# Slot lists loaded in the mixing stage, filler products ahead of the first expert, and four weight chunks issued without a wait

## Chip, core and metric

The kernel runs on one core of one Trainium2 chip (trn2). The metric is device microseconds of one execution, from the first to the last instruction with what the launch adds around it; a lower number is better. The number quoted for a kernel is the median of its runs.

## What is computed

The reference is one step of a decoder layer over 1024 prompt tokens and 8 x 4 sample tokens of width 1024, all in float32:

```python
mod = silu(c) @ w_ada + b_ada                       # sh1, sc1, g1, sh2, sc2, g2
h = rmsnorm(x, norm1) * (1 + sc1) + sh1
q, f, i, g, v = split(h @ w_in)
o_a, S = hgrn2_mix(q, f, i, g, lb, hgrn_norm, S0)   # recurrent heads
o_b, hist = pool_mix(v, hist, start, w_pool, pool_scale)
x = x + g1 * (concat(o_a, o_b) @ w_out)
h2 = rmsnorm(x, norm2) * (1 + sc2) + sh2
x = x + g2 * moe(h2, ...)                           # top 4 of 32 experts, d_ff 1024
y = rmsnorm(x, final_norm)
```

`moe` picks four experts for each token, multiplies the token's row with the expert's 1024 x 2048 gate and up weights, applies the clamped SwiGLU, multiplies with the 1024 x 1024 down weights and adds the result, weighted by the router, into the token's row.

## The kernel before, in words

The program has two functions that run one after the other, each a block of five engine programs: `mixing` (line 94) and `experts` (line 1517 on). Each block ends when all five engine programs have come to its end; then the semaphores of `mixing` are cleared and all engines meet in a barrier (lines 85 and 86, called at the end of `mixing`). Only then does an engine program of `experts` begin. Line 98 is the line under which the profile books the end of the block of `mixing`.

**The end of mixing.** For each tile of 128 tokens GpSimd (POOL) scatters, by four indirect DMAs (line 1378), one 12-byte entry for each token and chosen expert (row, target row, weight) into the DRAM list `slots`, grouped by expert. The semaphore `listed` counts their landings, 64 a tile, and POOL's program ends with a wait for `64 * (TILES + 1)`. VectorE (DVE) meanwhile works out the item table (which expert, how many rows); SyncE (SP) stores it to DRAM at line 341, waits until it has landed, and then for all other stores. ScalarE (ACT) ends with the stores of the pooling history (lines 896 and 898) and a wait for them (line 899).

**The start of experts.** The work is a list of items: up to 128 rows of one expert, with a tail of up to 64 rows more. One item needs 12 MB of the expert's weights, as 12 chunks of 1 MB, `raw[0..11]`: chunks 0 to 7 are gate and up weights, 8 to 11 down weights. For the first item:

- chunks 0 to 3 are already in the space of `w_out`; `mixing` loaded them while it was still running.
- SP loads the table (line 1650) and the expert biases `b_gu` (line 1652, two DMAs), then waits for `xg` and `xg_t`, the gathered rows (lines 1663 and 1664), and only then issues chunks 4 to 11 (line 1661). Later items' chunks are issued as each buffer comes free.
- ACT issues three DMAs for the slot lists of the first item, `idx` and twice `idx_u` (lines 2067 and 2069), before its first product of work.
- POOL waits for `idx`, gathers the 128 rows `xg` from DRAM by an indirect DMA (line 1753), waits for `idx_u`, gathers the tail rows `xg_t` (line 1739), and goes on to the lists of the next item.
- TensorE (PE) waits for `xg`, transposes it in eight products (line 1809), then reads the table and takes its branches (a chain of register reads and branches on PE's own sequencer), and begins the first item with the bias products (line 1878), which wait for `sel`, for `xlo` of both halves and for `bgu`.
- Weights are split into a high and a low part of float32r: ACT writes `hi` (line 2007), DVE the rest `lo` (line 2099), in 24 grains an item over a ring of eight buffers. PE takes three products a grain for each half (lines 1885, 1886 and 1888).
- The biases are split in the same way: ACT writes `bgu` (line 2074), DVE subtracts (line 2193), then selects the expert (`sel`, line 2152), and splits the transposed rows (`xlo`, line 2103, after ACT's line 2011). All four stand on DVE's queue in this order, as `split_lo(0, 0..1)`, `bgu`, `select`, `rows_lo`, `split_lo(0, 2..)`.

After the first item the loop is the same for every item: PE's products, ACT's and DVE's splits, SP's reloads, POOL's gathers. PE's three variants of an item (no tail, 32 rows, 64 rows) are separate code behind branches (lines 1612 and 1615 are where the variants join again).

Of the kernel before, what the change touches and what calls it, by code (L numbers as in the profile page):

```python
# [24 lines left out]
I32 = mybir.dt.int32  # L25
# [5 lines left out]
P = 128  # L31
D = 1024
KT = D // P
# [6 lines left out]
NB, TS = 8, 4  # L40
NS = NB * TS
TILES = NTOK // P
# [13 lines left out]
TAIL = max(TAILS)  # L56
# [37 lines left out]
def mixing(nc, a, scratch, out, keep):  # L94


    s = Signals(nc, "mix")
    with ExitStack() as ctx:
        def sb(name, shape, dt=F32):
            return ctx.enter_context(nc.sbuf_tensor(name, shape, dt))  # L100
# [37 lines left out]
        f, q, k, lf, b, eb, kend, dk = (sb(n, [P, HW]) for n in ("f", "q", "k", "lf", "b", "eb", "kend", "dk"))  # L138
# [521 lines left out]
        def _(act):  # L660
# [235 lines left out]
            act.dma_start(out["H_p"][0, 0], x[P - HIST:P, HW:D]).then_inc(s["vrow_out"], 16)  # L896
            for j in range(NB):
                act.dma_start(out["H_s"][0, j, HIST - TS:HIST, :], x[j * TS:(j + 1) * TS, 0:HW]).then_inc(s["vrow_out"], 16)
            act.wait_ge(s["vrow_out"], 16 + 16 * NB)

        @block.vector
        def _(dve):
# [614 lines left out]
def experts(nc, a, scratch, out, keep):  # L1517

    s = Signals(nc, "moe")
# [4 lines left out]
    DN = KT // 2  # L1524
    with ExitStack() as ctx:
        def sb(name, shape, dt=F32):
            return ctx.enter_context(nc.sbuf_tensor(name, shape, dt))

        def ps(name):
            return ctx.enter_context(nc.psum_tensor(name, [P, 512], F32))  # L1530
# [5 lines left out]
        identm = keep["ident"]  # L1536
        bgu = sb("bgu", [P, 2 * FF], F32R)
        eye = sb("eye", [P, E])
        sel = sb("sel", [P, P], F32R)
        idx = sb("idx", [P, 3], I32)  # L1540
        spark = sb("spark", [1, 2])
        nxt = sb("nxt", [P, 3], I32)
        now = sb("now", [P, 3], I32)
        idx_t = sb("idx_t", [P, 3], I32)
        nxt_t = sb("nxt_t", [P, 3], I32)
        idx_u = sb("idx_u", [P, 3], I32)
        nxt_u = sb("nxt_u", [P, 3], I32)
        now_u = sb("now_u", [P, 3], I32)
        now_t = sb("now_t", [P, 3], I32)
# [10 lines left out]
        pg = [[ps(f"pg{u}{b}") for b in range(2)] for u in range(2)]  # L1560
# [88 lines left out]
        def _(sp):  # L1649
# [6 lines left out]
            def load(e, c):  # L1656
                if c < KT:
                    dst, src = raw[c][:, :, :].rearrange("p u n -> p (u n)"), gu_view[bass.ds(e, 1), c].rearrange("o p n -> (o p) n")
                else:
                    dst, src = raw[c][:, :, :], dn_view[bass.ds(e, 1), :, 2 * (c - KT):2 * (c - KT) + 2, :].rearrange("o p k n -> (o p) k n")  # L1660
                sp.dma_start(dst, src).then_inc(s[f"raw{c}"], 16)

            sp.wait_ge(s["xg"], 16)
            sp.wait_ge(s["xg_t"], 16)
            for c in range(KT // 2, KT + DN):
                if c == KT + DN - 1:
                    sp.wait_ge(s["bgu"], 1)
                load(0, c)
# [55 lines left out]
        def _(pool):  # L1724
# [13 lines left out]
            def gather_tail():  # L1738
                pool.indirect_dma_start(xg_t[:, :], None, scratch["h2"][:, :],
                                        bass.IndirectOffsetOnAxis(ap=idx_u[0:TAIL, 0:1], axis=0)).then_inc(s["xg_t"], 16)  # L1740

            def rotate(item):
# [6 lines left out]
                pool.wait_ge(s["nxt"], item + 1)  # L1749
                load_slots(item + 1)  # L1750

            pool.wait_ge(s["first_idx"], 16)
            pool.indirect_dma_start(xg[:, :], None, scratch["h2"][:, :],
                                    bass.IndirectOffsetOnAxis(ap=idx[:, 0:1], axis=0)).then_inc(s["xg"], 16)
            pool.wait_ge(s["first_idx_u"], 16 * (P // TAIL))
            gather_tail()
            for g in range(P // TAILS[0]):
                pool.dma_start(idx_t[g * TAILS[0]:(g + 1) * TAILS[0], :], scratch["slots"][P:P + TAILS[0], :]).then_inc(s["first_idx_t"], 16)
# [43 lines left out]
        def _(pe):  # L1802
            def transpose_rows(item, half, bank=pt[1]):
                if half == 0:
                    pe.wait_ge(s["xg"], item * 16 + 16)
                elif bank is pt[1]:
                    pe.wait_ge(s["xlo"], item * 2 + 1)
                for c in range(4):
                    last = pe.transpose(bank[:, c * P:(c + 1) * P], xg[:, (half * 4 + c) * P:(half * 4 + c + 1) * P], identm[:, :])
                last.then_inc(s["x_ps"], 1)  # L1810
# [138 lines left out]
            def foot(i):  # L1949
# [3 lines left out]
                for n in range(2):  # L1953
# [4 lines left out]
                            last.then_inc(s["used"], 1)  # L1958
                    last.then_inc(s[f"y_mm{n}"], 1)

            for half in range(2):
                transpose_rows(0, half, pt[1 - half])
            pe.wait_ge(s["bgu"], 1)
            pe.wait_ge(s["table"], 16)
            per_class(pe, item, head, foot)
# [36 lines left out]
        def _(act):  # L2002
# [61 lines left out]
            act.wait_ge(s["spark"], 1)  # L2064
            act.sem_inc(s["y0"], 1)
            act.sem_inc(s["y_t"], 1)
            act.dma_start(idx[:, :], scratch["slots"][0:P, :]).then_inc(s["first_idx"], 16)
            for g in range(P // TAIL):
                act.dma_start(idx_u[g * TAIL:(g + 1) * TAIL, :], scratch["slots"][P:P + TAIL, :]).then_inc(s["first_idx_u"], 16)
            for q in range(2):  # L2070
                split_hi(0, q)
            act.wait_ge(s["b_in"], 32)
# [183 lines left out]
def build(nc, a, out):  # L2256
    def dram(name, shape, dt=F32):
        return nc.dram_tensor(name, shape, dt, kind="Internal").ap()

    scratch = {  # L2260
        "mod": dram("mod", (NC, MODS * D)),
        "x1": dram("x1_rows", (NT, D)),
        "h2": dram("h2_rows", (NT, D)),
        "slots": dram("slots", (SLOTS, 3), I32),
        "table": dram("item_table", (ITEMS + 2, 3), I32),
        "acc": dram("moe_rows", (ROWS, D)),
    }
    with ExitStack() as ctx:
        keep = {
            "pdense": ctx.enter_context(nc.sbuf_tensor("pdense", [P, TILES + 1, E], F32)),  # L2270
            "ident": ctx.enter_context(nc.sbuf_tensor("ident", [P, P], F32)),
            "w_out": ctx.enter_context(nc.sbuf_tensor("w_out", [P, KT, D], F32)),
        }
        mixing(nc, a, scratch, out, keep)
        experts(nc, a, scratch, out, keep)
# [22 lines left out]
```

## Time and profile before

| what | value |
|---|---|
| median of 3 runs | 2290.75 us (2287.56 to 2292.14) |
| the profiled execution | 2288.41 us |
| its span, first to last instruction | 2286.6 us |
| mean granted TensorE clock, share of full speed | 0.967 |
| PE busy | 2132.7 us (93%) |
| end of the barrier between `mixing` and `experts` | 707.1 us into the span |

The span begins with the program's first instruction, and all times below are microseconds from there. A granted clock of 1.00 is the TensorE's 2.4 GHz, 0.50 is 1.2 GHz. Engines with a q behind their name (SPq, POOLq, PEldq) are the sequencers: waits, branches, and DMA issues, which are not counted as busy. "DMA to landing" is the time from a DMA's issue until its last semaphore increment.

### The profile page before, as it was taken

The page shows a single profiled execution, that of the slowest core. Times are in us where ns is not written, and L with a number is a line of the kernel's source. Part 1 is how long each engine was busy: PE and PEld are TensorE (multiplying, and loading weights), DVE is VectorE, ACT ScalarE, POOL GpSimd, SP SyncE. Part 2 cuts the span into 40 slices and gives each one's busy share as a digit, 9 for nine tenths or more (in the row PEclk, how much of TensorE's full clock was granted, in tenths as well). Part 3 has the DMA queues.
Part 4 walks back from the last instruction along what each step waited for, and adds up shares of the span by engine and source line. Part 5 has one row for each costly group of instructions (what it writes and reads, how often), then busy time and mean ns, then how long its engine had stood idle before and what let it go on. Part 6 is the DMA issues. An engine that isn't in the chain of part 4 may idle for free.

```text
span 2286.6 us, 39069 instructions
## 1 busy us (share of the span) xinstructions
PE 2132.7 (93%) x12277; PEld 1546.4 (68%) x12278; DVE 1592.7 (70%) x2209; ACT 1263.6 (55%) x1677; POOL 696.8 (30%) x937
## 2 busy tenths in 40 slices
PE   5989999999885999999999999999999999999996
PEld 4767776677654676676676667777676676777552
DVE  3344544444457777778786769988797798899657
ACT  1233333333334566666674657867676686777543
POOL 2223333234353222223232214332233233334120
PEclk8999999999976999999999999999999999999997
DMA  9870011100227888778896769989898798999664
GB/s 374 312 250 10 28 37 37 37 19 16 81 74 255 338 310 306 270 282 312 293 332 234 262 237 357 374 320 346 295 337 327 282 332 320 355 347 388 224 216 168
DMA packets 147467, 554.06 MB, mean 242 GB/s; under 512 B 21264, under 2 KB 39965, under 8 KB 113045
## 3 DMA queue, kind: packets, MB, share of 16 engines
q1 hardware_dynamic: 123247, 502.20, 57.3%
q0 software_dynamic: 22384, 47.49, 9.3%
q10 hardware_dynamic: 1790, 3.75, 0.5%
q8 instruction: 29, 0.48, 0.1%
q14 instruction: 17, 0.14, 0.0%
HBM read 512.31 MB, written 41.25 MB: 242 GB/s over the span
## 4 chain that ended last, share of the span: by engine, by line
PE 53%; DVE 6%; issue 5%; ACT 4%; DMA 1%; DVEq 0%; ACTq 0%; SPq 0%; POOL 0%
PE pg L1885 9%; PE pg L1888 8%; PE pg L1886 8%; PE py L1844 6%; PE py L1820 4%; PE py L1821 4%; PE py L1824 4%; PE pg L1858 3%; DVE lo L2099 2%; ACT hi L2007 2%; PE pt L1815 1%; PE pg L1878 1%; PE py L1837 1%; DVE pair L2117 1%; DVE pair L2113 1%
## 5 line engine op out<-in xcount | busy, mean ns | idle before, releaser
L2099 DVE TENSOR_TENSOR lo<-raw,hi 128x1024 fp32r<-128x1024 f32 x528 | 619.8, 1220 | 114.9 <-ACT hi L2007 113.8
L2007 ACT ACTIVATE hi<-raw 128x1024 fp32r<-128x1024 f32 x528 | 530.7, 1051 | 92.5 <-PE pg L1888 88.6
L1885 PE MATMUL pg<-hi,xs 128*128 128x512 f32 x1056 | 424.6, 402 | 0.0
L1886 PE MATMUL pg<-lo,xs 128*128 128x512 f32 x1056 | 415.8, 394 | 0.0
L2099 DVE TENSOR_TENSOR lo<-w_out,hi 128x1024 fp32r<-128x1024 f32 x272 | 312.5, 1220 | 60.9 <-ACT hi L2007 60.9
L1888 PE MATMUL pg<-hi,xs 128*128 128x512 f32 x1056 | 332.4, 396 | 0.0
L2007 ACT ACTIVATE hi<-w_out 128x1024 fp32r<-128x1024 f32 x272 | 265.5, 1049 | 19.5 <-SPq L1654 13.8
L1885 PEld LDWEIGHTS pg<-hi,xs 128*128 128x128 f32 x1056 | 198.7, 188 | 74.3 <-issue 16.5
L1820 PE MATMUL py<-hi,aT 128*128 128x512 f32 x528 | 221.4, 419 | 12.6 <-ACT aT L2019 5.2
L1888 PEld LDWEIGHTS pg<-hi,xs 128*128 128x128 f32 x1056 | 198.8, 188 | 48.0
L1886 PEld LDWEIGHTS pg<-lo,xs 128*128 128x128 f32 x1056 | 198.8, 188 | 43.5
L1821 PE MATMUL py<-lo,aT 128*128 128x512 f32 x528 | 210.3, 398 | 0.0
L383 PE MATMUL X<-hT,w_in 128*128 128x128 f32 x1536 | 187.9, 280 | 0.8 <-issue 0.8
L1787 POOL DMA_INDIRECT moe_rows<-actm,now x33 | 99.9, 3027 | 290.5 <-ACT actm L2060 290.5
L383 PEld LDWEIGHTS X<-hT,w_in 128*128 128x128 f32 x1536 | 182.8, 198 | 1.2 <-issue 1.2
L1824 PE MATMUL py<-hi,aT 128*128 128x512 f32 x528 | 178.4, 399 | 0.8 <-DVE aT L2146 0.8
L1820 PEld LDWEIGHTS py<-hi,aT 128*128 128x128 f32 x528 | 100.5, 190 | 52.5 <-issue 22.1
L1782 POOL DMA_INDIRECT moe_rows<-pair,now_u x16 | 23.4, 1462 | 363.7 <-ACT pair L2052 363.7
L501 PE MATMUL X<-w_out,mixT 128*128 128x512 f32 x256 | 113.3, 601 | 9.1 <-issue 5.9
L1824 PEld LDWEIGHTS py<-hi,aT 128*128 128x128 f32 x528 | 99.7, 190 | 26.6 <-DVE aT L2146 2.6
L1821 PEld LDWEIGHTS py<-lo,aT 128*128 128x128 f32 x528 | 100.7, 191 | 18.8
L391 PE MATMUL X<-w_in,hT 128*128 128x512 f32 x256 | 112.0, 595 | 0.0
(432 smaller groups left out, 2982.4 us busy)
## 6 DMA issues: line engine op xcount, KB each, us to landing
w_out<-in_w_gu SPq DMA_DIRECT2D x136, 1024.0 KB, 9.2
raw<-in_w_gu SPq DMA_DIRECT2D x132, 1024.0 KB, 10.0
raw<-in_w_down SPq DMA_DIRECT2D x132, 1024.0 KB, 8.8
w_out<-in_w_ada SPq DMA_DIRECT2D x10, 2048.0 KB
w_in<-in_w_in SPq DMA_DIRECT2D x5, 2048.0 KB, 19.7
moe_rows<-small SPq DMA_DIRECT2D x9, 512.0 KB, 9.2
w_in<-in_w_ada SPq DMA_DIRECT2D x2, 2048.0 KB
xr<-in_x_prompt SPq DMA_DIRECT2D x8, 512.0 KB
```

Of the source, the lines that this page charges most:

```text
L383: last = pe.matmul(bank[:, m * T:(m + 1) * T], w_in[:, kt, first + m * P:first + (m + 1) * P], hT[:, kt * T:(kt + 1) * T], start=(kt == 0) ...
L391: last = pe.matmul(bank[0:T, :], hT[:, kt * T:(kt + 1) * T], w_in[:, kt, first:first + HW], start=(kt == 0), stop=(kt == KT - 1))
L501: last = pe.matmul(bank[0:T, :], mixT[:, kt * T:(kt + 1) * T], w_out[:, kt, n * 512:(n + 1) * 512], start=(kt == 0), stop=(kt == KT - 1))
L1820: pe.matmul(py[n][:, :], aT[:, kt, 0, :], hi[q % RING][:, n, :], start=(kt == 0), stop=False)
L1821: pe.matmul(py[n][:, :], aT[:, kt, 0, :], lo[q % RING][:, n, :], start=False, stop=False)
L1824: return pe.matmul(py[n][:, :], aT[:, kt, 1, :], hi[(GU + kt) % RING][:, n, :], start=False, stop=(kt == KT - 1))
L1844: last = pe.matmul(py[u][g * T:(g + 1) * T, :], xs_t[:, kt * T:(kt + 1) * T], raw[kt][:, part(T, u), g * W:(g + 1) * W], start=False, stop ...
L1885: pe.matmul(pg[u][b][:, :], xs[:, kt, 0, :], wh[:, u, :], start=False, stop=False)
L1886: pe.matmul(pg[u][b][:, :], xs[:, kt, 0, :], wl[:, u, :], start=False, stop=False)
L1888: last = pe.matmul(pg[u][b][:, :], xs[:, kt, 1, :], wh[:, u, :], start=False, stop=(kt == KT - 1))
L2007: act.activation(hi[q % RING][:, :, :], grain(q % GRAINS), ACT.Copy).then_inc(s["hi"], 1)
L2099: dve.tensor_tensor(lo[q % RING][:, :, :], grain(q % GRAINS), hi[q % RING][:, :, :].bitcast(F32), ALU.subtract).then_inc(s["lo"], 1)
```

## The change

The loads of `idx` and `idx_u` for the first item move from ACT's program in `experts` to the end of ACT's program in `mixing`, behind a wait for `listed`; their tiles move to the storage that both functions share; ACT's last wait in `mixing` covers them, and POOL's two waits for them in `experts` go. SP issues chunks 4 to 7 before its waits for the gathered rows. PE runs 15 extra 128 x 128 products before the transposes of the first rows and 10 behind them; their results are overwritten.

```diff
             for j in range(NB):
                 act.dma_start(out["H_s"][0, j, HIST - TS:HIST, :], x[j * TS:(j + 1) * TS, 0:HW]).then_inc(s["vrow_out"], 16)
-            act.wait_ge(s["vrow_out"], 16 + 16 * NB)
+            act.wait_ge(s["listed"], 64 * (TILES + 1))
+            act.dma_start(keep["idx"][:, :], scratch["slots"][0:P, :]).then_inc(s["vrow_out"], 16)
+            for g in range(P // TAIL):
+                act.dma_start(keep["idx_u"][g * TAIL:(g + 1) * TAIL, :], scratch["slots"][P:P + TAIL, :]).then_inc(s["vrow_out"], 16)
+            act.wait_ge(s["vrow_out"], 16 + 16 * NB + 16 * (1 + P // TAIL))
...
-        idx = sb("idx", [P, 3], I32)
+        idx, idx_u = keep["idx"], keep["idx_u"]
...
-        idx_u = sb("idx_u", [P, 3], I32)
...
+            for c in range(KT // 2, KT):
+                load(0, c)
             sp.wait_ge(s["xg"], 16)
             sp.wait_ge(s["xg_t"], 16)
-            for c in range(KT // 2, KT + DN):
+            for c in range(KT, KT + DN):
                 if c == KT + DN - 1:
                     sp.wait_ge(s["bgu"], 1)
                 load(0, c)
...
-            pool.wait_ge(s["first_idx"], 16)
             pool.indirect_dma_start(xg[:, :], None, scratch["h2"][:, :],
                                     bass.IndirectOffsetOnAxis(ap=idx[:, 0:1], axis=0)).then_inc(s["xg"], 16)
-            pool.wait_ge(s["first_idx_u"], 16 * (P // TAIL))
             gather_tail()
...
+            def run_in(count):
+                for k in range(count):
+                    pe.matmul(pg[k % 2][1][:, 0:P], identm[:, :], identm[:, :], start=True, stop=True)
+
+            run_in(15)
             for half in range(2):
                 transpose_rows(0, half, pt[1 - half])
+            run_in(10)
             pe.wait_ge(s["bgu"], 1)
             pe.wait_ge(s["table"], 16)
             per_class(pe, item, head, foot)
...
             act.sem_inc(s["y_t"], 1)
-            act.dma_start(idx[:, :], scratch["slots"][0:P, :]).then_inc(s["first_idx"], 16)
-            for g in range(P // TAIL):
-                act.dma_start(idx_u[g * TAIL:(g + 1) * TAIL, :], scratch["slots"][P:P + TAIL, :]).then_inc(s["first_idx_u"], 16)
             for q in range(2):
                 split_hi(0, q)
...
+            "idx": ctx.enter_context(nc.sbuf_tensor("idx", [P, 3], I32)),
+            "idx_u": ctx.enter_context(nc.sbuf_tensor("idx_u", [P, 3], I32)),
```

## Rows read from the trace of the kernel before

**Rows 1.** The page's part 1: busy us, share of the span, instructions.

```profile
PE 2132.7 (93%) x12277; PEld 1546.4 (68%) x12278; DVE 1592.7 (70%) x2209; ACT 1263.6 (55%) x1677; POOL 696.8 (30%) x937
```

**Rows 2.** Busy time by stretch: hand-over, first item, a later item (845 to 853).

```profile
core 0: us, PE busy (x) PEld busy (x) DVE busy (x) ACT busy (x) POOL busy (x), PEclk, DMA share, GB/s
...
707.00:716.25 9.25, 0.00 (x0) 0.00 (x0) 6.90 (x8) 4.86 (x4) 4.60 (x7) 0.50 0.52 142
716.25:720.10 3.85, 1.97 (x8) 1.57 (x8) 2.16 (x5) 2.44 (x4) 0.43 (x5) 0.50 0.41 121
720.10:724.10 4.00, 3.98 (x9) 3.14 (x10) 4.00 (x5) 3.98 (x5) 3.49 (x7) 0.50 1.00 416
724.10:728.10 4.00, 4.00 (x19) 3.23 (x18) 3.61 (x5) 2.88 (x4) 0.10 (x1) 1.00 0.83 310
...
758.20:761.60 3.40, 3.24 (x8) 2.56 (x9) 2.57 (x3) 0.79 (x2) 0.00 (x0) 0.50 1.03 434
744.00:752.00 8.00, 6.83 (x34) 4.96 (x33) 7.57 (x11) 5.33 (x8) 3.65 (x7) 1.00 1.02 421
845.00:853.00 8.00, 7.15 (x39) 5.51 (x38) 7.12 (x10) 4.25 (x7) 3.33 (x7) 1.00 0.99 403
```

**Rows 3.** Timeline of the hand-over: start us, length us, engine, line, operation.

```profile
707.44 0.41 ACTq L2067 DMA_DIRECT2D idx<-slots  x1
...
707.88 1.18 ACTq L2069 DMA_DIRECT2D idx_u<-slots  x2
...
711.34 1.01 POOL L1753 DMA_INDIRECT xg<-h_rows,idx  x1 [10.76 <-DMA idx<-slots]
...
716.25 1.97 PE L1809 MATMUL pt<-ident,xg 128*128 128x128 f32 x8 [21.54 <-DMA xg<-h_rows,idx]
...
717.34 2.14 SPq L1661 DMA_DIRECT2D raw<-in_w_gu  x4
```

**Rows 4.** Lines 98 and 86, block's end and barrier: duration ns, start us.

```profile
L98 POOLq COMPARE_BRANCH  x1: 41/41/41, 702.0 to 702.0; - x1
...
L98 POOLq DRAIN  x1: 3262/3262/3262, 702.1 to 702.1; - x1
...
L86 SPq EVENT_SEMAPHORE  x1: 17/17/17, 707.1 to 707.1; - x1
```

**Rows 5.** Waits of SP's queue from 690 to 735: us, times, longest us.

```profile
SPq L98 <- DMA item_table<-tab_f: 2.3, 1, 2.3
```

**Rows 6.** Line 1753, the first gather: from its issue to its landing.

```profile
DMA to landing us min/median/max: 4.9/4.9/4.9
```

**Rows 7.** Line 1735, the 33 gathers of the later items: the same.

```profile
DMA to landing us min/median/max: 4.8/6.3/9.5
```

**Rows 8.** Line 1735 from 725 to 800 alone, two gathers: the same.

```profile
DMA to landing us min/median/max: 8.2/8.8/9.5
```

**Rows 9.** Timeline again: the bias split, and the first products of the item.

```profile
711.98 1.91 ACT L2074 ACTIVATE bgu<-raw 128x2048 fp32r<-128x2048 f32 x1 [0.86 <-DMA raw<-in_b_gu]
...
713.99 2.28 DVE L2193 TENSOR_TENSOR bgu<-raw,bgu 32x2048 fp32r<-32x2048 f32 x1 [1.40 <-ACT bgu L2074]
...
716.30 0.23 DVE L2152 CAST sel<-eye 128x128 fp32r<-128x128 f32 x1
...
718.89 0.69 DVE L2103 TENSOR_TENSOR xs<-pt,xs 128x512 fp32r<-128x512 f32 x1 [0.16 <-ACT xs L2011]
...
720.12 1.22 PE L1878 MATMUL pg<-bgu,sel 128*128 128x512 f32 x2 [1.90 <-DVE xs L2103]
```

**Rows 10.** Waits of all engines from 690 to 735: us, times, longest us.

```profile
ACT hi L2007 <- DMA raw<-in_w_gu: 3.8, 2, 1.9
...
PEld pg L1878 <- issue: 2.3, 1, 2.3
```

**Rows 11.** Line 1612, PE's branch behind an item's variant: ns min/median/max.

```profile
L1612 PEldq COMPARE_BRANCH  x50: 67/172/6018, 724.4 to 2171.7; - x50
```

**Rows 12.** Timeline of PE: the first product behind that branch.

```profile
758.36 0.79 PE L1820 MATMUL py<-hi,aT 128*128 128x512 f32 x1 [3.60 <-DVE lo L2099]
```

## The prediction

> **What bounds the kernel now.** I read the page's busy shares first: PE is busy for 93% of the span [rows 1]. From the first item to the last, what makes PE start later ends the kernel later by about as much. The change touches some ten microseconds between the two functions, so the next view is the stretches there [rows 2]: from 707.0 to 716.25 PE does nothing at all, from 716.25 to 720.1 it is busy for 1.97 us of 3.85, and only from 720.1 on does it work without a break, for 4.0 us at a granted clock of 0.50 and then at 1.00. The timeline says what that idle time waits for [rows 3]. The barrier ends at 707.1 [rows 4], ACT issues the slot list at 707.44, POOL's gather starts at 711.34 when the list has landed, PE's transposes start at 716.25 when the rows have landed. Behind them stand two chains, and the later one releases the first bias products at 720.12 [rows 9]: DVE's second `xlo` ends at 718.89 + 0.69 = 719.58, and PE's own sequencer needs from 716.25 to 720.1 for the table reads and branches, which the wait list books as 2.3 us of "issue" before the weight load of line 1878 [rows 10].
>
> **The slot lists.** Removed from the path: the list's load, from the barrier's end to POOL's gather, 711.34 - 707.1 = 4.2 us. What is left of it is the 0.3 us between a release and the start of an issue, so the gather could start 3.9 us earlier. Added: ACT's three issues at the end of `mixing`, 0.41 + 1.18 = 1.6 us [rows 3], and their landing. They can start when `listed` is complete; POOL passes the same wait at 702.0 [rows 4], so the last issue ends at 703.6. A small DMA on quiet engines, SP's table store, took 2.3 us behind its issue [rows 5]: 705.9, and 0.2 us for ACT's own way to the block's end, 706.1. The block ends today at 702.15 + 3.26 = 705.4 with POOL's drain [rows 4], SP's wait beside it. So the barrier moves by 0 us (if the lists land 0.7 us faster) to 1.3 us (if they take the 3.6 us that the list's load took from 707.44 until POOL went on at 711.3, the upper end, since that one shared the engines with the bias loads). I take 0.5, which is nearer to the quiet row. Nothing else stands behind ACT's new wait on its queue, so only the barrier feels it. Everything in `experts` moves by it, except where a wait ends later anyway. On ACT's queue 1.6 us of issues go in front of the first `hi`; that has slack up to 711.98, where ACT waits for the biases, so it is worth nothing; without that cover it would be worth 1.6.
>
> **The gather beside 4 MB of weights.** The gather now starts at 707.1 + 0.5 + 0.3 = 707.9. Before, its landing took 4.9 us [rows 6], with nothing else in flight but the end of the bias loads. Now SP has four more 1 MB loads on the same engines about 1 us after the gather's issue. The later gathers, which share the engines with such loads, took 4.8 to 9.5, median 6.3 [rows 7]; the two of the first 80 us, when SP's loads stand in a long queue, took 8.2 and 9.5 [rows 8]. I take 6.3, because at its issue this gather finds only the bias loads in front and not yet a queue: the rows land at 714.2 instead of 716.25, with bounds of 712.8 and 717.4. The Trainium skill ("DMA: Bandwidth & Descriptors", section "Queues, rings and completion order") speaks against this part: each DMA engine takes turns between the queues only packet by packet, some 9 to 17 descriptors at a time; at the page's 27 GiB/s an engine and 8 KB descriptors that is an estimated 2.5 to 4.8 us of waiting for the gather, so a landing of 7.4 to 9.7 us, the upper part of the trace's spread, and by it the sum below would be 0 to 2.2 us. SP's later waits, for both gathers, now hold only chunks 8 to 11 back; before they held all eight until 717.34, and the loads in front keep the engines busy until after 720, so nothing is lost there.
>
> **The two chains behind the rows.** PE's sequencer chain needs the same 3.85 us after the transposes start; the ten fillers must also run there. Eight transposes took 1.97 us at half clock [rows 3], 0.25 each, so ten fillers of the same 128 x 128 shape take at most 2.5 us, together 4.5; at full clock half of that, inside the 3.85. I take 4.1, between the two, as the clock may rise on the way: PE is ready at 714.2 + 4.1 = 718.3. The fifteen in front take at most 3.7 us from 707.7 and are over by 711.5, well before the rows. DVE's chain hangs on the biases and not on the rows: from ACT's start at 711.98 to the end of `sel` at 716.53 are 4.55 us [rows 9], and two `xlo` of 0.69 with their gaps take 1.45 more. The bias loads move with the barrier (+0.5) and now share the engines with the gather (0 to 1.5; I take 0.5): 713.0 + 4.55 + 1.45 = 719.0, later than PE's 718.3. So the first bias products start at 719.1 instead of 720.12. **Gain 1.0 us**; the biases alone limit it to 1.8, and with the late ends of barrier, biases and gather it becomes a loss of about 1.3.
>
> **The clock.** PE runs 4.0 us at half clock behind 720.1 [rows 2], after 22 us without a product. In these 4 us it does 9 products, at full clock 19 in as many [rows 2], so full clock from the start would save at most 4.0 x 10/19 = 2.1 us, at worst nothing. With the fillers PE works from the landing of the rows without a break, 4 us before the item begins, which is as long as the half-clock stretch of 720.1 to 724.1 itself lasted before the clock rose. **I take 1.2 us**, over the middle because of that equal length, and not all, because 0.8 us of idling is left before the biases.
>
> **The earlier chunks.** ACT waited twice for gate and up chunks, 3.8 us in all [rows 10], and DVE is behind it. They land about 8 us sooner now. PE has its own work meanwhile: from 744 to 752 it is busy for 6.83 us, in a later item's equal stretch for 7.15 [rows 2]. **Gain 0.3 us**, between 0 and that 1.2 us of idle time.
>
> **Sum.** 1.0 + 1.2 + 0.3 = 2.5 us. The profiled execution took 2288.41 us, 2.3 below the median of the three runs shown (2290.75); the mean of these four is 2289.7, and I set the sum against it: 2287.2. A measurement of this kernel can tell about 0.2% or 4.6 us from no change, so on these terms I expect a gain too small to be told.
>
> **Rivals.** (a) *The fillers don't lift the clock*, so that part doesn't do what it was written for: the idle time between them and the first bias product is enough to keep 0.50. The stretch from 716.25, 1.97 us of work and then 1.9 idle, stayed at 0.50 and speaks for it; the continuous 4 us speak against. 2287.2 + 1.2 = 2288.4. (b) *The gather is late*, 9.5 us as the slowest of [rows 7]: the rows land at 717.4, PE is ready at 721.5, 1.4 us later than now, and the clock and chunk terms just make up for it: 2289.6. The two gathers of [rows 8] are for it, the median of [rows 7] and the order of the issues against it. The packet rule of the Trainium skill quoted above gives this case at its upper end. (c) *Slower: the gather stands behind all four chunks.* The bias loads end at 712.5, 4 MB at the 416 GB/s of 720.1 to 724.1 [rows 2] last until 722.6, the rows land at 724 and the item starts 4.1 later, 8 us after today; less 1.5 for clock and chunks that is 6.5, 2296.2. It decides as soon as a landing takes over 9.6 us (707.9 + 9.6 + 4.1 = 721.6, 1.5 after today's 720.1), where the clock and chunk terms no longer pay for it; no gather of [rows 7] took longer than 9.5. (d) *PE's code.* At the end of the first item a branch took 6.02 us, otherwise 0.17 [rows 11], PE idled 3.6 us before its next product at 758.36 [rows 12], and then ran 3.4 us at half clock [rows 2], which is 1.8 lost by the 9 and 19 products above: I read this as PE waiting for its instructions, 5.4 us in all. The fillers push PE's later code along by 50 instructions, so such a wait can go (2281.8) or come (2292.6).
>
> **How the numbers follow.** The forecast has 0.53, (a) 0.12, (b) 0.16, (c) 0.04, (d) 0.15, of which 0.09 for a gain. Likeliest time 2287.2. The forecast's own bounds are 2284.5 (biases, clock and chunks at their best) and 2291; a median of three runs adds about 1.5 on each side. The range 2282.0 to 2293.0 takes in (a), (b) and most of (d), and leaves (c) out. Faster by over 0.2% is under 2286.2: two fifths of the forecast, the gain in (d), a little of (a) and (b), 0.35. Slower is over 2295.3: (c) and the tail of (d), 0.07. Same 0.58.
>
> **What would show it.** In the changed profile: the barrier ends near 707.6; POOL's gather starts within 0.5 us of it; its landing takes 6 to 7 us; PE's line 1878 is released by DVE's `xlo` near 719, with `bgu` in front of it; the clock is at 1.00 before 722; ACT no longer waits for gate and up chunks; the first item's branch still takes some 6 us. Wrong would be a gather of over 9 us, a barrier later than 708.5, or a distance from the first bias product to the span's end that differs by more than 3 us from today's, which would mean that the loop itself changed.

## The result and the profile after

| | before | after |
|---|---|---|
| median of 4 runs each | 2291.44 us (2287.56 to 2292.40) | 2276.99 us (2272.54 to 2279.46) |
| ratio, 95% interval | | 0.9938 (0.9918 to 0.9957) |
| the profiled execution, its span | 2288.41, 2286.6 us | 2279.46, 2277.5 us |

The change is faster by 14.5 us, where the prediction's sum was 2.5, and outside the range. The page's part 1 of the changed kernel, against [rows 1]:

```profile
PE 2121.3 (93%) x12327; PEld 1555.6 (68%) x12328; DVE 1594.9 (70%) x2209; ACT 1263.4 (55%) x1677; POOL 697.9 (31%) x937
```

PE has 50 products more (the 25 fillers, each recorded as two) and is busy for 11.4 us less. No term of the prediction makes a product shorter, so the first thing to do is to split the span at four marks that both traces have. The third item is the first that needs nothing of the hand-over any more.

| stretch of the profiled execution, us | before | after | difference |
|---|---|---|---|
| start of the span to the barrier's end | 707.09 | 711.83 | +4.74 |
| barrier to the first bias product | 13.03 | 14.16 | +1.13 |
| first two items | 102.05 | 104.38 | +2.33 |
| third item's first bias product to the span's end | 1464.39 | 1447.13 | -17.26 |

All that the prediction reckoned with lies in the first three rows, and they are no better. The gain lies in the loop, whose code the change doesn't touch. There the same item takes less time. The window view of one item without a tail, from its first bias product to the next item's, in the kernel before and then in the changed one (columns as in [rows 2]):

```profile
2032.28:2069.87 37.59, 36.74 (x165) 29.38 (x164) 35.52 (x38) 29.38 (x35) 15.29 (x16) 1.00 1.01 370
```

```profile
2025.77:2062.59 36.82, 35.91 (x166) 29.35 (x164) 35.33 (x38) 29.34 (x35) 14.89 (x16) 1.00 1.01 376
```

The clock is 1.00 in both, ACT and the weight loads are busy as long as before, and PE's 165 products take 0.83 us less. Where PE doesn't set the pace, nothing is won: two other items without a tail took 38.96 and 37.85 us before and 38.89 and 37.81 after, although PE's busy time falls in them too (in the first from 37.21 to 36.42 us). The timeline of PE inside the same item shows it product by product; the first column is the start. Before:

```profile
2040.18 0.40 PE L1885 MATMUL pg<-hi,xs 128*128 128x512 f32 x1
2040.41 0.39 PE L1886 MATMUL pg<-lo,xs 128*128 128x512 f32 x1
2040.64 0.40 PE L1885 MATMUL pg<-hi,xs 128*128 128x512 f32 x1
2040.88 0.39 PE L1886 MATMUL pg<-lo,xs 128*128 128x512 f32 x1
2041.11 0.63 PE L1888 MATMUL pg<-hi,xs 128*128 128x512 f32 x2
2041.58 0.40 PE L1885 MATMUL pg<-hi,xs 128*128 128x512 f32 x1
```

After:

```profile
2033.52 0.39 PE L1888 MATMUL pg<-hi,xs 128*128 128x512 f32 x1
2033.74 0.39 PE L1889 MATMUL pg<-lo,xs 128*128 128x512 f32 x1
2033.97 0.39 PE L1888 MATMUL pg<-hi,xs 128*128 128x512 f32 x1
2034.19 0.39 PE L1889 MATMUL pg<-lo,xs 128*128 128x512 f32 x1
2034.42 0.62 PE L1891 MATMUL pg<-hi,xs 128*128 128x512 f32 x2
2034.88 0.39 PE L1888 MATMUL pg<-hi,xs 128*128 128x512 f32 x1
```

The listed lengths are almost the same, since each contains the way through the array; what differs is the distance of the starts, the pitch. A grain of six products takes 1.40 us before (2041.58 - 2040.18) and 1.36 after (2034.88 - 2033.52), 0.2333 and 0.2267 us a product.

What in the change can reach these products? Not the code, but the storage. `idx` and `idx_u` now lie in the storage of both functions, ahead of the chunks. Each takes 32 bytes of a partition, so everything between them and their old places lies 64 bytes higher: `raw[4..11]`, `hi`, `lo`, `table`, `bgu`, `eye`, `sel`. What stood behind them is unmoved: `xs` and `aT`, the stationary operands of the products. In the compiled programs `hi[0]` begins at byte 116480 of a partition before and 116544 after, `xs` at 202304 in both.

The hand-over itself, in the timeline of the changed kernel (columns as in [rows 3]):

```profile
712.64 1.01 POOL L1757 DMA_INDIRECT xg<-h_rows,idx  x1 [7.52 <-POOLq L86]
...
717.87 1.91 ACT L2080 ACTIVATE bgu<-raw 128x2048 fp32r<-128x2048 f32 x1 [2.81 <-DMA raw<-in_b_gu]
...
719.64 1.09 PE L1812 MATMUL pt<-ident,xg 128*128 128x128 f32 x8 [2.60 <-DMA xg<-h_rows,idx]
...
719.89 2.28 DVE L2199 TENSOR_TENSOR bgu<-raw,bgu 32x2048 fp32r<-32x2048 f32 x1 [2.48 <-ACT bgu L2080]
...
720.57 2.40 PE L1966 MATMUL pg<-ident 128*128 128x128 f32 x20
...
722.34 1.28 DVE L2109 TENSOR_TENSOR xs<-pt,xs 128x512 fp32r<-128x512 f32 x2
...
725.99 0.79 PE L1881 MATMUL pg<-bgu,sel 128*128 128x512 f32 x1 [3.02 <-issue]
```

Set against [rows 3, 9] by the distance from the barrier's end: the gather is issued at 0.81 instead of 4.25, the rows land at 7.8 instead of 9.2, `xlo` is done at 11.8 instead of 12.5. But ACT's split of the biases starts at 6.0 instead of 4.9, and the first bias products start at 14.2 instead of 13.0, 2.4 us after `xlo` has been done.

### The profile page after: what moved, and what is told of

It reads as the page before. It is cut to its first block, busy times and chain, and to the rows that moved or that the text cites. A ratio compares the mean times of both kernels' runs of the same rounds, so it can differ in the third digit from the quotient of the medians.

```text
span 2277.5 us, 39169 instructions
## 1 busy us (share of the span) xinstructions
PE 2121.3 (93%) x12327; PEld 1555.6 (68%) x12328; DVE 1594.9 (70%) x2209; ACT 1263.4 (55%) x1677; POOL 697.9 (31%) x937
## 4 chain that ended last, share of the span: by engine, by line
PE 52%; DVE 6%; ACT 5%; issue 5%; ACTq 0%; DVEq 0%; DMA 0%; SPq 0%
PE pg L1888 9%; PE pg L1889 8%; PE pg L1891 8%; PE py L1847 6%; PE py L1823 4%; PE py L1824 4%; PE py L1827 4%; PE pg L1861 3%; ACT hi L2016 3%; DVE lo L2105 2%; PE pt L1818 1%; PE pg L1881 1%; PE py L1840 1%; DVE pair L2123 1%; DVE pair L2119 1%
## 5 line engine op out<-in xcount | busy, mean ns | idle before, releaser
L1888 PE MATMUL pg<-hi,xs 128*128 128x512 f32 x1056 | 417.8, 396 | 0.0
L1891 PE MATMUL pg<-hi,xs 128*128 128x512 f32 x1056 | 326.0, 390 | 0.0
L1823 PE MATMUL py<-hi,aT 128*128 128x512 f32 x528 | 219.8, 416 | 14.9 <-DVE lo L2105 9.4
```

The costliest lines, as they stand in the source:

```text
L1823: pe.matmul(py[n][:, :], aT[:, kt, 0, :], hi[q % RING][:, n, :], start=(kt == 0), stop=False)
L1888: pe.matmul(pg[u][b][:, :], xs[:, kt, 0, :], wh[:, u, :], start=False, stop=False)
L1891: last = pe.matmul(pg[u][b][:, :], xs[:, kt, 1, :], wh[:, u, :], start=False, stop=(kt == KT - 1))
```

## Experiments

### The storage alone, and everything but the storage

`e1_tiles_only`: the kernel before with the two tiles in the shared storage, nothing else.

```diff
-        idx = sb("idx", [P, 3], I32)
+        idx, idx_u = keep["idx"], keep["idx_u"]
...
-        idx_u = sb("idx_u", [P, 3], I32)
...
+            "idx": ctx.enter_context(nc.sbuf_tensor("idx", [P, 3], I32)),
+            "idx_u": ctx.enter_context(nc.sbuf_tensor("idx_u", [P, 3], I32)),
```

> The kernel before with one edit: the tiles idx and idx_u stand in the storage both functions share, so that the chunks, hi and lo of the experts start 64 bytes further on; all loads, waits and products stay as before. Theory P (the place of hi and lo): PE's float32r products of the items come 0.2267 us apart instead of 0.2333, an item without a tail takes 36.8 us instead of 37.6, and the kernel takes about 15 us less than before (2276, ratio 0.9935). Theory H (the three edits at the hand-over make the gain): no difference from before, ratio 1.000. Theory C (the position of PE's code, pushed on by the fillers): no difference either, since PE's code is the same.

Measured: 2276.67 us, ratio 0.9932 (0.9914 to 0.9949). The whole gain is there with none of the three intended edits (slot lists, chunks, fillers). From the third item to the end it takes 1447.16 us, the changed kernel 1447.13.

`e2_old_places`: the changed kernel with three tiles allocated ahead of `raw`, so that `raw`, `hi` and `lo` lie as far from a multiple of 512 bytes as before.

```diff
+        table = sb("table", [1, (ITEMS + 2) * 3], I32)
+        spark = sb("spark", [1, 2])
+        nxt = sb("nxt", [P, 3], I32)
...
-        table = sb("table", [1, (ITEMS + 2) * 3], I32)
...
-        spark = sb("spark", [1, 2])
-        nxt = sb("nxt", [P, 3], I32)
```

> The changed kernel, all its edits in place, with table, spark and nxt placed ahead of the chunks, so that chunks, hi and lo stand at the same address modulo 512 bytes as in the kernel before. Theory P: the products are 0.2333 us apart again, an item without a tail takes 37.6 us, and what is left of the change is the hand-over alone: ratio to before 0.999 to 1.001. Theory H and theory C: as fast as the changed kernel, ratio 0.994.

Measured: 2293.81 us, ratio 1.0010 (1.0000 to 1.0021). All intended edits without the new places are worth nothing, at best; the loop takes 1464.33 us, as before.

`e3_no_fill`: the changed kernel without both calls of `run_in`. `e4_chunks_wait`: the changed kernel with chunks 4 to 7 behind the waits for the rows again.

```diff
-            run_in(15)
...
-            run_in(10)
```

```diff
-            for c in range(KT // 2, KT):
-                load(0, c)
             sp.wait_ge(s["xg"], 16)
             sp.wait_ge(s["xg_t"], 16)
-            for c in range(KT, KT + DN):
+            for c in range(KT // 2, KT + DN):
```

> The changed kernel without the 15 and the 10 filler products. Theory P with a wait for bgu in front of PE's table reads: the first bias product stays at about 14.1 us behind the barrier (14.15 in the changed kernel, 13.03 in the one before), since the wait for bgu sets it and not the fillers; the clock is at 0.50 for the first 4 to 7 us of the item as in the changed kernel; total within 2 us of the changed kernel, ratio to before 0.994. Rival F (the ten fillers hold PE's queue and delay its table reads): the first bias product comes about 2 us earlier, near 12 us behind the barrier. Theory C: the gain of the loop goes, ratio 1.000.

> The changed kernel with chunks 4 to 7 of the first expert back behind the waits for the gathered rows. If these loads share the engines with the gather and the bias loads, both land earlier: the gather in 4.9 us instead of 7.0, the biases about 1 us earlier (5 instead of 6 us behind the barrier), and with them bgu and the first bias product, near 13 us behind the barrier instead of 14.15; the chunks land 7 us later, and ACT waits for two of them again, about 4 us. Theory P: total within 2 us of the changed kernel. Theory H: the gain shrinks by the part that the chunks had.

Measured: 2275.25 us, 0.9925 (0.9903 to 0.9946), and 2275.90 us, 0.9922 (0.9898 to 0.9945). Neither part can be told from nothing by the times. The traces say more, and are read below. `e3_no_fill` met its forecast of 14.1 us for the first bias products (14.4) by luck: the biases were split by 9.0 us behind the barrier, earlier than forecast, but the rows landed only at 10.5. In `e4_chunks_wait` gather, biases and first bias products came later than forecast (6.6, 6.0 and 14.0 us instead of 4.9, 5 and 13), and ACT waits for one chunk, 0.8 us, not for two.

### Which place counts

The next four leave the code alone and put unused bytes between tiles of the kernel before: `pad_a` ahead of `raw[4]`, `pad_b` between `hi[7]` and `lo[0]`, `pad_c` behind the small tiles, ahead of `xg_t`. `f1_hi_lo_32` has `pad_a` with 32 bytes and `pad_c` with 96, `f2_lo_only` has `pad_b` and `pad_c` with 64 each, `f3_all_0` only `pad_c` with 64, `f4_hi_lo_64` only `pad_a` with 64. The three places together, each drawn with 64 bytes:

```diff
+        pad_a = sb("pad_a", [P, 16])
...
         hi = [sb(f"hi{j}", [P, 2, 512], F32R) for j in range(RING)]
+        pad_b = sb("pad_b", [P, 16])
         lo = [sb(f"lo{j}", [P, 2, 512], F32R) for j in range(RING)]
...
+        pad_c = sb("pad_c", [P, 16])
         xg_t = sb("xg_t", [TAIL, D])
```

> The kernel before with 32 unused bytes per partition ahead of raw4 and 96 behind sel, so that hi and lo start 32 bytes past a multiple of 128 while xs and aT stay 64 past one. Theory 'own place' (a product's pitch depends on where its moving operand, hi or lo, starts, 0 or 64 past a multiple of 128): no forecast between its two cases, anything from 2277 to 2291 us, pitch 0.2267 to 0.2333 us. Theory 'match' (fast when the moving operand starts at the same place modulo 128 as the stationary one, xs or aT): no match, so no gain, 2291 us, pitch 0.2333.

> The kernel before with 64 unused bytes between hi7 and lo0 and 64 behind sel: raw and hi stay where they were (0 past a multiple of 128), lo moves to 64 past one, xs and aT stay 64 past one. Both theories of the operand's place, 'own place' and 'match': only the products on lo become fast, 0.2267 us, those on hi stay at 0.2333, and the time falls by about a third of 14.5 us, to 2286 us. Rival 'raw' (what counts is where the weight chunks or the biases lie, for the DMA's writes or for ACT's and DVE's accesses): raw is unmoved, all pitches stay at 0.2333, 2291 us.

> The kernel before with 64 unused bytes behind sel: raw, hi and lo stay 0 past a multiple of 128, xs and aT move from 64 past one to 0. 'Own place' of the moving operand: nothing changes, 2291 us, pitch 0.2333. 'Match': both operands now start alike, full gain, 2277 us, pitch 0.2267.

> The kernel before with 64 unused bytes ahead of raw4: raw, hi and lo move to 64 past a multiple of 128 as in the changed kernel, but xs and aT move with them, to 0 past one. 'Own place' of the moving operand: full gain, 2277 us, pitch 0.2267. 'Match': still 64 apart, no gain, 2291 us, pitch 0.2333.

Measured: 2290.60 us, 0.9990 (0.9981 to 1.0000); 2286.77, 0.9979 (0.9968 to 0.9990); 2290.48, 0.9995 (0.9985 to 1.0004); 2291.50, 0.9999 (0.9990 to 1.0009). The same item's window in `f2_lo_only`, and then in `f4_hi_lo_64`:

```profile
2030.06:2067.49 37.43, 36.56 (x165) 29.41 (x164) 35.49 (x38) 29.32 (x35) 14.63 (x16) 1.00 1.00 374
```

```profile
2034.51:2072.09 37.58, 36.73 (x165) 29.38 (x164) 35.52 (x38) 29.39 (x35) 14.98 (x16) 1.00 1.00 365
```

`f4_hi_lo_64` falsifies the theory of the moving operand's own place: `hi` and `lo` lie exactly where the changed kernel has them, and PE needs 36.73 us as before. Only the distance to `xs` and `aT` is as before there, 192 modulo 256. But "match modulo 128" falls too: in `f3_all_0` both operands start at a multiple of 128, and nothing is won. `f2_lo_only` met its time of 2286 us for another reason than the one on record: PE saves 0.18 of the 0.83 us, and over the loop the products on `hi` and on `lo` have the same median pitch, 0.232 us with `xs` and 0.231 with `aT`, at distances of 64 and 128; neither kind gets to a median of 0.227. What is left is a distance modulo 256 or 512, with values between for some distances.

`g1_match_0` makes that distance 0 by moving the other side: the ten small tiles go behind `aT`, so that `xs` and `aT` come down by 320 bytes while `raw`, `hi` and `lo` stay. `g2_xs_only` moves `idx` and `idx_u` behind `xs`, which brings `xs` down by 64 and leaves `aT`.

```diff
-        idx = sb("idx", [P, 3], I32)
...
-        idx_u = sb("idx_u", [P, 3], I32)
...
         xs = sb("xs", [P, KT, 2, P], F32R)
+        idx = sb("idx", [P, 3], I32)
+        idx_u = sb("idx_u", [P, 3], I32)
```

(`g2_xs_only`; `g1_match_0` does the same with `idx` to `now_t`, behind `aT`.)

> The kernel before with the ten small tiles of twelve or eight bytes allocated behind aT instead of ahead of xg_t: raw, hi and lo stay where they were, xs and aT move down by 320 bytes, so that moving and stationary operands start at the same place, 0 past a multiple of 256 and of 512. Theory 'match modulo 256' (the pitch depends on the distance between the moving and the stationary operand, and is short when that is a multiple of 256): pitch 0.227 us, 2277 us. Rival 'distance of 256 modulo 512 only': pitch 0.230 us or more, 2285 to 2291 us. Rival 'the chunks' (raw has to move): nothing changes, 2291 us.

> The kernel before with idx and idx_u allocated behind xs: xs (with xg, xs_t and xg_t) moves down by 64 bytes, to the distance from hi and lo that it has in the changed kernel; raw, hi, lo, pair, actm and aT stay. Theory 'match': the gate and up products (stationary xs) get the short pitch, 0.227 us, the down products (stationary aT) keep 0.231 to 0.236; two thirds of the products, so some 9 of the 14.5 us, 2282 us. Rival 'the chunks or the ring have to move': 2291 us, all pitches as before.

Measured: 2273.55 us, 0.9918 (0.9894 to 0.9942), and 2278.02 us, 0.9940 (0.9918 to 0.9962). The windows of the item, `g1_match_0` first:

```profile
2022.06:2058.87 36.81, 35.90 (x165) 29.34 (x164) 35.32 (x38) 29.34 (x35) 14.15 (x16) 1.00 1.01 371
```

```profile
2022.06:2059.08 37.02, 36.15 (x166) 29.36 (x165) 35.40 (x38) 29.35 (x35) 14.84 (x16) 1.00 1.00 375
```

`g1_match_0` has the full gain with `hi` and `lo` at their old places, so it is the distance, and modulo 256: the changed kernel's is 256 modulo 512, this one's 0. `g2_xs_only` separates the two kinds of products inside one kernel. Its timeline of PE, first a grain of gate and up products (stationary `xs`, distance 0), then one of down products (stationary `aT`, distance 192):

```profile
2027.09 0.39 PE L1885 MATMUL pg<-hi,xs 128*128 128x512 f32 x1
...
2028.45 0.39 PE L1885 MATMUL pg<-hi,xs 128*128 128x512 f32 x1
...
2053.48 0.39 PE L1820 MATMUL py<-hi,aT 128*128 128x512 f32 x1
...
2054.88 0.39 PE L1820 MATMUL py<-hi,aT 128*128 128x512 f32 x1
```

1.36 us for the one grain and 1.40 for the other, with the same `hi` and `lo`, the same engines beside them and the same clock. That isn't a difference of gate and up from down products as such: in the changed kernel, where `aT` too has the distance 0, the same grain of down products takes 1.36 us.

```profile
2058.51 0.39 PE L1823 MATMUL py<-hi,aT 128*128 128x512 f32 x1
...
2059.87 0.39 PE L1823 MATMUL py<-hi,aT 128*128 128x512 f32 x1
```

Each product's pitch follows the distance between its own two operands. Two thirds of the products gained, and the loop from the third item on takes 1452.96 us, 11.4 of the 17.3 us less.

| kernel | `hi`, `lo` minus `xs` and `aT`, modulo 256 | third item to the end, us |
|---|---|---|
| before, `e2`, `f4` | 192, 192 | 1464.39, 1464.33, 1464.44 |
| `f1` | 96, 96 | 1464.62 |
| `f3` | 128, 128 | 1463.48 |
| `f2` | `hi` 64, `lo` 128 | 1460.00 |
| `g2` | 0 to `xs`, 192 to `aT` | 1452.96 |
| after, `e1`, `g1` | 0, 0 | 1447.13, 1447.16, 1447.31 |
| `e3`, `e4`, `h1`, `h2` | 0, 0 | 1447.12, 1446.91, 1446.86, 1446.74 |

### The hand-over

In all twelve traces of kernels with the wait for `bgu` ahead of the table reads, the first bias products come 3.8 to 3.9 us after the later of two events: DVE's split of the biases and the landing of the rows (the start of the transposes). In the kernel before the two coincide within 0.02 us (713.99 + 2.28 = 716.27 and 716.25), so that [rows 3, 9] fit either cause. PE's sequencer reads the table three times; these are the reads of the kernel before, the changed one and `h1_late_wait`, with the first and the last start:

```profile
L1586 PEldq TENSOR_LOAD <-table x3: 303/321/500, 716.6 to 718.9; - x3
L1589 PEldq TENSOR_LOAD <-table x3: 309/322/506, 722.4 to 724.8; - x3
L1589 PEldq TENSOR_LOAD <-table x3: 311/321/502, 717.4 to 719.7; - x3
```

In the kernel before they start 0.4 us after the transposes, in the changed one 2.8 us after them and 0.3 after the end of DVE's split. Two runs take the wait away from there. `h1_late_wait` is the changed kernel with PE's wait for `bgu` in the bias products, behind the table reads and branches; `h2_late_wait_15` is the same without the ten fillers behind the transposes.

```diff
             def bias(i, b):
                 if b == 0:
+                    pe.wait_ge(s["bgu"], 1)
                     pe.wait_ge(s["sel"], i + 1)
...
             run_in(10)
-            pe.wait_ge(s["bgu"], 1)
             pe.wait_ge(s["table"], 16)
```

> The changed kernel with PE's wait for bgu moved from ahead of the table reads into the bias products. Theory 'stacked wait' (first bias product = the later of bgu's end and the start of the transposes, plus 3.8 us for PE's table reads and branches): the reads now run while DVE works on bgu, and the first bias product starts at the later of xlo's end and the transposes' start plus 3.8, 12 to 12.5 us behind the barrier instead of 14.15, or up to 14 if the ten fillers hold PE's sequencer back. Time 0 to 2.5 us below the changed kernel, 2274.5 to 2277. Rival (the 3.8 us are something else, for instance the load of the instructions behind the branch, and start only with the last wait): first bias product at xlo's end plus 3 us or more, no gain.

> The kernel of the run before without the ten fillers behind the transposes; the fifteen in front stay. Theory 'stacked wait': first bias product 11.8 to 12.5 us behind the barrier, at the later of xlo's end and the transposes' start plus 3.8; without the ten products the clock falls to 0.50 or stays there into the item, which costs up to 2 us against the run before if that one starts at 1.00. Time 2274 to 2277 us. If the run before starts later than this one, the fillers hold PE's sequencer.

Measured: 2273.13 us, 0.9924 (0.9907 to 0.9942), and 2272.24 us, 0.9914 (0.9894 to 0.9934), both a little below their forecasts. In `h1_late_wait` the first bias products start 13.1 us behind the barrier instead of 14.2, 2.3 after the end of DVE's split, where it had been 3.8: the reads do run beside it. They start 4.9 after the transposes, which is 3.8 and about one more: the first table read comes 1.4 us after the transposes instead of 0.4, and what PE's sequencer issues in between are the ten fillers. Without them, in `h2_late_wait_15`, the read comes 0.2 us after the transposes and the first bias products 3.83. But there the gather took 10.5 us, so they start 15.1 us behind the barrier and not 11.8 to 12.5 as expected. The clock, in the windows of `h1_late_wait` from 3.5 us behind the barrier on:

```profile
711.30:720.87 9.57, 5.11 (x44) 4.72 (x43) 6.60 (x7) 6.62 (x8) 3.12 (x6) 1.00 1.01 339
720.87:724.87 4.00, 3.99 (x17) 3.30 (x18) 4.00 (x5) 3.97 (x6) 2.58 (x3) 1.00 1.01 418
724.87:728.87 4.00, 4.00 (x19) 3.30 (x18) 4.00 (x4) 3.48 (x4) 3.34 (x7) 1.00 1.01 404
```

And in the changed kernel:

```profile
719.64:725.98 6.34, 3.33 (x28) 3.14 (x28) 6.06 (x7) 6.34 (x9) 1.63 (x3) 0.95 1.01 383
725.98:729.98 4.00, 3.99 (x9) 3.14 (x10) 4.00 (x4) 2.11 (x4) 2.03 (x3) 0.50 0.99 409
729.98:733.98 4.00, 4.00 (x14) 3.20 (x13) 1.73 (x3) 1.94 (x2) 2.68 (x6) 0.72 1.04 405
```

In both the fillers raise the clock to 1.00 before the rows land. In the changed kernel PE then idles for 3.02 us, the clock is back at 0.50 when the item begins, and 9 products are done in its first 4 us. In `h1_late_wait` PE idles for 1.60 us, the clock stays at 1.00, and it is 17. The two gains, some 1 and 2 us, are given back within the same item, as the wait list of PE says (us in total, times, longest):

```profile
PE pt L1812 <- DMA xg<-h_rows,idx: 6.9, 2, 4.1
```

2.8 of it is for the first item's rows; for 4.1 us, until 748.4, PE waits for those of the second item, and of the two gathers up to 800 us one took 14.1. From the barrier to the third item `h1_late_wait` needs 115.7 us, the kernel before 115.1, `e1_tiles_only` 115.6, the changed kernel 118.5.

No version clearly beats the changed kernel: the intervals of `g1_match_0`, `h1_late_wait` and `h2_late_wait_15` overlap its own.

## Why the prediction was wrong

**What it left out.** The change was taken as three parts and their costs; that "their tiles move to the storage that both functions share" was costed nowhere, and no rival had it. It is the whole gain: 17.3 us of the loop. The last sentence on what would show it named the symptom, a distance from the first bias product to the span's end that differs by over 3 us, "which would mean that the loop itself changed". It differs by 14.9 (1566.4 and 1551.5).

**The slot lists.** Right. POOL passes `listed` 5.1 us before the barrier's end in [rows 4] (702.0, 707.1) and 5.6 us before it in the changed kernel (706.2, 711.8): +0.5, as taken. That the profiled barrier is 4.7 us later, past the 708.5 that the prediction allowed it, comes for 4.2 us from before `listed`; over all fourteen traces it ends between 706.2 and 713.5, and `g2_xs_only` and `f3_all_0`, both with the old `mixing`, have 706.2 and 711.5. The gather is issued 0.8 us behind the barrier, forecast 0.3.

**The gather.** Taken as 6.3 us; in the changed kernel's trace, by its line:

```profile
DMA to landing us min/median/max: 7.0/7.0/7.0
```

In the six kernels that issue it at once it took 6.6 to 10.5 us, in the eight that wait for the list 4.5 to 5.4. My 6.3 was too low in all six, though rival (b), 9.5, is farther from the changed kernel's trace. The landing goes with the chunk loads issued within 3 us of the barrier's end: 6.6 us with none (`e4_chunks_wait`), 7.0 to 7.3 with one (the changed kernel, `e2_old_places`, `h1_late_wait`), 9.6 with four (`e3_no_fill`) and 10.5 with two (`h2_late_wait_15`), one execution each. The packet rule of the Trainium skill ("DMA: Bandwidth & Descriptors", section "Queues, rings and completion order"), by which the estimate was 7.4 to 9.7, stood nearer to the five runs with such loads than my choice from [rows 7]; one of them, 9.6, lies inside it. Here are the gathers of `e4_chunks_wait` and `e3_no_fill`:

```profile
DMA to landing us min/median/max: 6.6/6.6/6.6
```

```profile
DMA to landing us min/median/max: 9.6/9.6/9.6
```

**The biases.** I had put 0.5 us on their sharing the engines with the gather; ACT's split of them starts 6.0 us behind the barrier in the changed kernel, 4.9 before. But it isn't the gather, nor the chunks. In `e3_no_fill` both are in flight at once with the bias loads, and the split starts at 4.7 (the barrier ended at 711.5):

```profile
716.21 1.91 ACT L2074 ACTIVATE bgu<-raw 128x2048 fp32r<-128x2048 f32 x1 [1.47 <-DMA raw<-in_b_gu]
```

It starts at 6.0 to 6.5 in the five kernels with fillers ahead of the transposes and at 4.7 to 4.9 in the nine without. So the fifteen fillers, on which the prediction put no cost since they "are over by 711.5, well before the rows", cost the biases 1.1 to 1.6 us. How they do it isn't shown. What the five traces have, and the nine haven't, is a 16 KB DMA of the kind "instruction" 1.1 to 2.1 us behind the barrier, beside the bias loads, for 1.0 to 1.7 us; the line of the DMA view of the changed kernel from 705 to 727 (packets, MB, share of 16 engines):

```profile
q8 instruction: 1, 0.02, 0.4%
```

**The two chains.** The step that failed is "PE's sequencer chain needs the same 3.85 us after the transposes start". The wait for `bgu` stands ahead of the reads on PE's own queue, so the chain starts with the later of the two, and with the biases 1.2 us later the first bias products came 14.2 us behind the barrier: 1.1 later than before, where the forecast (719.1, with the barrier at 707.6) had them 1.5 earlier. Before, both ends coincided; I took the wrong one. The table reads in the changed kernel and `h1_late_wait` show it. The bound of 1.8 us that "the biases alone" set on the gain doesn't come out of the rows either: with the barrier at +0.5 and no sharing they give 720.12 - (712.48 + 4.55 + 1.45 + 0.1) = 1.5.

**The clock.** The forecast of 1.2 us had rival (a) against it, and (a)'s outcome came: the fillers do lift the clock, but the idle time before the bias products loses it again, longer than forecast (3.0 us, not 0.8) because of the chain. The slow stretch even grew from 4.0 us to 6.2. Without any filler (`e3_no_fill`) it lasted 5.8, until 731.7. With the shorter idle of `h1_late_wait` the step works as meant.

**The earlier chunks.** ACT's waits of [rows 10] for gate and up chunks are gone from the wait list, as forecast; but the first item took 46.45 us instead of 45.42, and 44.14 in `e4_chunks_wait` without the early chunks, so no gain from them is seen there.

**PE's code** (rival d). The fillers are 50 weight loads and 50 products in the trace, not 50 instructions in all, and the stall of [rows 11, 12] is still there: 6.24 us in the same branch after 6.02, and the branch of the second item's variant now takes 6.80 instead of 4.77. PE idles 3.9 and 5.5 us behind the two, 3.6 and 3.5 before, which is as much as the 2.3 us that the first two items lost.

```profile
L1615 PEldq COMPARE_BRANCH  x50: 67/172/6243, 730.4 to 2163.1; - x50
```

From the barrier to the third item the change thus costs 3.5 us in this execution; with the same edits `e2_old_places` loses 0.3, the variants `e3`, `h1` and `h2` lose 0.6 to 1.6, and `e4_chunks_wait` gains 1.4. That the three intended edits can't be told from no change holds for `e2_old_places`, the change without its side effect, but not the 2.5 us of gain: it measures 2.9 us slower (ratio 1.0010, 1.0000 to 1.0021).

## What to carry to other kernels

A change that moves or adds a tile also moves every tile behind it: list the operands' addresses of both programs, and where the hottest products' two operands change their distance modulo 256 bytes, cost that first. To tell such a side effect from the intended one, run the allocation alone and the code alone. Before giving a chain a start, look for two releasers that end at the same time: here the trace of the kernel before couldn't tell which of them it waits for. And ask of work put into idle time what it makes others wait for: the fillers ran while PE had nothing to do, and the biases came later.

## What was not expected of the hardware

- A float32r product of 128 x 512 has a median pitch of 0.227 us (0.229 in some kernels for down products on `lo`) when its moving and its stationary operand start at a distance that is a multiple of 256 bytes within a partition, and of 0.230 to 0.236 at distances of 64, 96, 128 and 192; the absolute place doesn't count (`f4_hi_lo_64`, `g1_match_0`). It shows at a granted clock of 1.00 only: at 0.50 the pitch was 0.427 in both kernels. Why it is so the runs don't say; other distances, and a product with other shapes or types, weren't tried.
- The loop repeats to within 0.6 us: from the third item to the end the seven kernels with distance 0 took 1446.74 to 1447.31 us and the three with 192 took 1464.33 to 1464.44. Such a stretch tells 0.04% apart where the whole time, with a barrier that ends anywhere in 7 us, tells 0.1 to 0.2%.
- Products put into PE's idle time weren't free for the others: in the five kernels with fillers behind the barrier the bias loads were used 6.0 to 6.5 us behind it, in the nine without 4.7 to 4.9.
- A gather issued at once behind the barrier took 6.6 us beside the bias loads and fillers and 7.0 to 10.5 with chunk loads as well, instead of 4.5 to 5.4. How much of the 6.6 is for the biases and how much for the fillers no run separates.
